# All low parts on VectorE: the split of the weights and of x in a hybrid decoder layer on eight cores

## The chip, the cores and the metric

The kernel runs on 8 cores of one Trainium2 chip. Each core makes its own 128 rows of the output and computes on its own whatever of the other rows these need; the cores exchange nothing. The metric is the time of an execution on the slowest core, in us. The engines of a core are PE (TensorE, matmuls), DVE (VectorE), ACT (ScalarE), POOL (GpSimd) and SP (SyncE, which here only issues transfers). Each has a queue of its own, runs it in order, and waits for others at semaphores.

## The reference

One decoder layer in float32 with three causal token mixers side by side, for x of 1024 x 1024:

```python
h = x @ w_in                  # columns for all mixers, gates and merge gates
A = retention(rotary(q), rotary(k), v)          # 4 heads x 128, group norm
B = gated_delta_net(silu(conv(q, k, v)), beta, g)  # 4 heads x 128, chunks of 64, L2-normed q, k
C = sparse_attention(q, k, v)  # compressed, selected and windowed keys, 8 heads x 64
mix = sum(sigmoid(merge_b) * ((o_b * silu(gate_b)) @ w_branch_b) for b in (A, B, C))
out = layer_norm(ALPHA * x + mix @ w_out + ple)
```

The chunked form of mixer B needs the inverse of a unit lower triangular matrix for each chunk and head. A wrong selection of keys in C would show in the output, so the projections are computed to nearly float32.

## The kernel before, in words

**Split operands.** Every projection multiplies in a float32 form of TensorE that keeps part of the mantissa (fp32r). An operand is therefore split: hi = fp32r(raw), lo = raw - hi, and a product is three matmuls, hi x hi (L818), lo x hi (L819) and hi x lo (L820), summed in PSUM (`acc`). Which operand stands still depends on the group; the same lines serve both. ACT makes every hi by a copy (L1224 for weights, L1214 for x). The lo is a subtract of 128 x 1024 elements with both inputs in SBUF, on POOL (L743 weights, L739 x) or on DVE (L1393 weights, L1383 x).

**Two passes.** Keys and values of 1024 rows are computed in two halves of 512 rows. Their weights come in *shared units* of 256 columns, 1 MB each, `split(u, 0)` and `split(u, 1)` for a unit's two halves: 11 units in the first pass (0 to 10), 14 in the second (11 to 24). x is split by tiles of 128 rows, `xs(half, t)`. Two slots hold raw, hi and lo of a unit; the load of unit u + 2 is issued (mostly from ACT's queue, L1206) when PE has ended unit u. What only a core's own 128 rows need (queries, gates, merge gates, the projections at the end) comes in 74 *own halves* of 512 KB through a ring of seven slots, loaded by SP at L664 and split (`own_split(j)`) four ahead of their use. Three of the seven slots lie in the buffers of x, so a row that writes x_lo from x_raw at L743 or L1393 is a weight's low part too.

**The delta net beside it.** Conv, norm, keys' transposes (`turn`, L1420 on DVE), and per half: norms of k (L1457 to L1464), the triangular inverse of 32 x 32 blocks by substitution (`subst`: pairs of a product, L1482, and a subtract, L1484, on DVE, each waiting for the one before, L1486 at its end), a way through DRAM (`sub_dram`, `inv_dram`), merges of the blocks (L1496), and a recurrence over row tiles t: KS (PE L978, DVE L1504), V (PE L991, ACT L1275), S (PE L1000, DVE L1514). Rotary products run on POOL (L759), their sums on DVE (L1576, L1577). The retention's group norm is L1595 to L1607 on DVE. L1525 to L1561 are conv and norms of q and the output norm of the delta net.

**Order.** A function `plan()` writes one list of events (PLAN) for the whole core, and every engine runs over this list and issues its part of each event. The splits of unit u + 1 stand behind the first part of unit u. The steps of the delta net are put between the parts by estimated times (PAUSES, PART_TIME). So the place of an instruction in its engine's queue is the place of its event, and moving an event's instruction to another engine puts it at that place of the other queue.

**Who made which low part.** `lo_on_pool` gives POOL the second half of every shared unit, both halves of the units in POOL_UNITS = (2, 10, 13, 15, 16, 20), the own halves of even number, and (by a branch of its own) x's tiles of the first four for half 1. DVE had the rest. Two semaphores, `w_split_pool` and `w_split_dve`, count them; PE waits by `LO_COUNT`.

## Time and profile before

| | us |
|---|---|
| median of three runs | 742.05 |
| lowest, highest | 741.58, 746.38 |
| span of the profiled execution, slowest core | 736.1 |
| spans of the eight cores | 697.1 to 736.1 |
| PE busy | 611.8 |
| DVE busy | 408.0 (709 instructions) |
| ACT busy | 283.1 |
| POOL busy | 255.7 (175 instructions) |

The span runs from the first to the last instruction of the slowest core; the profiled execution's own whole time was not recorded, and the three runs are 5.5 to 10.3 us above its span. Times of the rows below are us from the span's start, on core 3. A number in square brackets at the end of a timeline row is the idle time of that engine before the row, and behind the arrow stands what ended it; without brackets there was none to speak of. Consecutive instructions of one line are drawn together as x2, x4 and so on. Durations of an engine's row reach over its overlap with the next one, so two rows may overlap by some 0.1 us.

### The profile page before, as it was taken

The page shows a single profiled execution, that of the slowest core. Times are in us where ns is not written, and L with a number is a line of the kernel's source. Part 1 is how long each engine was busy: PE and PEld are TensorE (multiplying, and loading weights), DVE is VectorE, ACT ScalarE, POOL GpSimd, SP SyncE. Part 2 cuts the span into 40 slices and gives each one's busy share as a digit, 9 for nine tenths or more (in the row PEclk, how much of TensorE's full clock was granted, in tenths as well). Part 3 has the DMA queues.
Part 4 walks back from the last instruction along what each step waited for, and adds up shares of the span by engine and source line. Part 5 has one row for each costly group of instructions (what it writes and reads, how often), then busy time and mean ns, then how long its engine had stood idle before and what let it go on. Part 6 is the DMA issues. An engine that isn't in the chain of part 4 may idle for free.

```text
span 736.1 us, 8749 instructions; the slowest of 8 cores (697.1 to 736.1 us)
## 1 busy us (share of the span) xinstructions
PE 611.8 (83%) x3401; PEld 517.4 (70%) x3401; DVE 408.0 (55%) x709; ACT 283.1 (38%) x406; POOL 255.7 (35%) x175
## 2 busy tenths in 40 slices
PE   2989969993879989996966478877799698999975
PEld 2978858992879868895756366666788356767854
DVE  3166754369932265755249975765344898232154
ACT  4155335315022144325322263552365555323241
POOL 1122116749471022255163254451163474000041
PEclk9999999997889999998987789999888988557578
DMA  8221241235121102131164464555798545000050
GB/s 252 71 100 58 65 142 63 80 119 179 47 68 59 58 11 105 58 115 58 34 178 146 122 196 132 151 171 137 195 298 289 201 142 173 1 0 1 0 172 29
DMA packets 41672, 82.33 MB, mean 112 GB/s; under 512 B 24608, under 2 KB 25632, under 8 KB 38048
## 3 DMA queue, kind: packets, MB, share of 16 engines
q1 hardware_dynamic: 36160, 50.85, 23.0%
q10 hardware_dynamic: 5472, 30.94, 12.6%
q8 instruction: 27, 0.44, 0.2%
q14 instruction: 13, 0.11, 0.0%
HBM read 78.62 MB, written 3.15 MB: 111 GB/s over the span
## 4 chain that ended last, share of the span: by engine, by line
PE 44%; DVE 29%; DMA 12%; issue 6%; ACT 5%; SPq 3%; POOL 1%; ACTq 0%; DVEq 0%; POOLq 0%
DMA w_raw_sb<-units 8%; PE acc L818 8%; PE acc L819 7%; PE acc L820 7%; DVE steps_sb L1484 5%; DVE steps_sb L1482 4%; PE bank_d L1115 3%; DVE w_lo_sb L1393 3%; PE bank_d L1099 3%; PE bank_a L1105 2%; ACT w_hi_sb L1224 2%; DVE mg_sb L1413 2%; SPq L708 2%; PE bank_d L1117 1%; PE bank_a L1068 1%
## 5 line engine op out<-in xcount | busy, mean ns | idle before, releaser
L743 POOL TENSOR_TENSOR w_lo_sb<-w_raw_sb,w_hi_sb 128x1024 fp32r<-128x1024 f32 x52 | 128.7, 2481 | 347.8 <-ACT w_hi_sb L1224 347.8
L818 PE MATMUL acc<-w_hi_sb,x_hi_sb 128*128 128x256 f32 (+2 forms) x378 | 127.8, 338 | 33.1 <-DVE w_lo_sb L1393 32.8
L1224 ACT ACTIVATE w_hi_sb<-w_raw_sb 128x1024 fp32r<-128x1024 f32 x92 | 93.4, 1051 | 121.8 <-DMA w_raw_sb<-units 101.5
L819 PE MATMUL acc<-w_lo_sb,x_hi_sb 128*128 128x256 f32 (+2 forms) x378 | 122.5, 324 | 0.0
L820 PE MATMUL acc<-w_hi_sb,x_lo_sb 128*128 128x256 f32 (+2 forms) x378 | 122.4, 324 | 0.0
L818 PEld LDWEIGHTS acc<-w_hi_sb,x_hi_sb 128*128 128x128 f32 x378 | 81.2, 215 | 38.8 <-issue 21.9
L818 PE MATMUL acc<-x_hi_sb,w_hi_sb 128*128 128x512 f32 (+2 forms) x224 | 89.7, 400 | 13.0 <-DVE w_lo_sb L1393 13.0
L820 PE MATMUL acc<-x_hi_sb,w_lo_sb 128*128 128x512 f32 (+2 forms) x224 | 86.1, 384 | 0.0
L819 PE MATMUL acc<-x_lo_sb,w_hi_sb 128*128 128x512 f32 (+2 forms) x224 | 85.8, 383 | 0.0
L1393 DVE TENSOR_TENSOR w_lo_sb<-w_raw_sb,w_hi_sb 128x1024 fp32r<-128x1024 f32 x40 | 60.0, 1502 | 44.3 <-ACT w_hi_sb L1224 44.0
L820 PEld LDWEIGHTS acc<-w_hi_sb,x_lo_sb 128*128 128x128 f32 x378 | 80.9, 214 | 3.3
L819 PEld LDWEIGHTS acc<-w_lo_sb,x_hi_sb 128*128 128x128 f32 x378 | 81.2, 215 | 2.8 <-issue 0.5
L743 POOL TENSOR_TENSOR x_lo_sb<-x_raw_sb,x_hi_sb 128x1024 fp32r<-128x1024 f32 x16 | 42.0, 2628 | 64.5 <-ACT x_hi_sb L1224 64.4
L818 PEld LDWEIGHTS acc<-x_hi_sb,w_hi_sb 128*128 128x128 f32 x224 | 44.6, 199 | 20.4 <-issue 12.6
L820 PEld LDWEIGHTS acc<-x_hi_sb,w_lo_sb 128*128 128x128 f32 x224 | 44.3, 198 | 7.7
L819 PEld LDWEIGHTS acc<-x_lo_sb,w_hi_sb 128*128 128x128 f32 x224 | 44.5, 199 | 6.9 <-issue 0.5
L1393 DVE TENSOR_TENSOR x_lo_sb<-x_raw_sb,x_hi_sb 128x1024 fp32r<-128x1024 f32 x16 | 24.2, 1512 | 33.2 <-ACT x_hi_sb L1224 32.9
L1484 DVE TENSOR_TENSOR steps_sb<-steps_sb 64x31 f32<-64x31 f32 (+15 forms) x62 | 38.8, 625 | 2.1
L1482 DVE TENSOR_TENSOR steps_sb<-steps_sb 64x31 f32<-64x31 f32 (+15 forms) x62 | 32.3, 522 | 6.2 <-DMA steps_sb<-eye_blocks 4.3
L759 POOL TENSOR_TENSOR rot_tmp_sb<-rot_raw_sb,cos_sin_sb 128x128 f32<-128x128 f32 x64 | 31.3, 527 | 10.9 <-DVE rows_sb L1577 5.1
L1224 ACT ACTIVATE x_hi_sb<-x_raw_sb 128x1024 fp32r<-128x1024 f32 x32 | 32.7, 1051 | 4.9 <-DMA x_raw_sb<-halves 4.3
L1325 ACT ACTIVATE area_sb<-bank_a 128x512 f32<-128x512 f32 (+1 forms) x24 | 13.2, 560 | 52.8 <-PE bank_a L1105 51.8
(316 smaller groups left out, 1062.1 us busy)
## 6 DMA issues: line engine op xcount, KB each, us to landing
w_raw_sb<-units ACTq DMA_DIRECT2D x23, 1024.0 KB, 5.1
w_raw_sb<-halves SPq DMA_DIRECT2D x38, 512.0 KB, 4.7
x_raw_sb<-halves SPq DMA_DIRECT2D x29, 512.0 KB, 4.7
x_raw_sb<-x_t SPq DMA_DIRECT2D x4, 512.0 KB, 11.0
w_raw_sb<-units SPq DMA_DIRECT2D x2, 1024.0 KB, 12.1
x_raw_sb<-x_t ACTq DMA_DIRECT2D x4, 512.0 KB, 6.9
w_raw_sb<-halves ACTq DMA_DIRECT2D x4, 512.0 KB, 3.7
area_sb<-w SPq DMA_DIRECT2D x2, 1024.0 KB, 7.5
```

What stands on the lines that cost most here:

```text
L708: sp.dma_start(kv_c[64 * odd:64 * odd + 64, c, g, :, half * NC // 2:(half + 1) * NC // 2], nsa_dram[c, 64 * g:64 * g + 64, half, odd::2]). ...
L743: pool.tensor_tensor(w_l, w_r, w_h.bitcast(F32), ALU.subtract).then_inc(w_split_pool, 1)
L759: ins = pool.tensor_tensor(rot_tmp[:, n, 2 * j:2 * j + 2], src, cos_sin[:, t:t + 1, f].broadcast_to([P, 2, P // 2]), ALU.mult)
L818: mm(dst, left_hi, right_hi, start=first, stop=False, skip_group_check=True)
L819: mm(dst, left_hi, right_lo, start=False, stop=False, skip_group_check=True)
L820: return mm(dst, left_lo, right_hi, start=False, stop=last, skip_group_check=True)
L1099: mm(bank[:, 0:WINK if q == 2 else HS], nq_t[rows, e % 4], keys, start=True, stop=True).then_inc(d_full, 1)
L1115: mm(bank[:, 0:DH], p_t[:, e % 2, j], vs[:, j, cols], start=j == 0, stop=j == 7)
L1224: act.activation(w_h, w_r, ACT.Copy).then_inc(w_hi_done, 1)
L1393: dve.tensor_tensor(w_l, w_r, w_h.bitcast(F32), ALU.subtract).then_inc(w_split_dve, 1)
L1482: st.chain(dve.tensor_tensor(tmp, sub_a[0:n, j + 1:, j:j + 1].broadcast_to([n, below, width]), sub_t[0:n, j:j + 1, 0:width].broadcast_to([ ...
L1484: st.chain(dve.tensor_tensor(sub_t[0:n, j + 1:, 0:width], sub_t[0:n, j + 1:, 0:width], tmp, ALU.subtract))
```

## The change

Every low part of the weights and of x is now computed by DVE, at the place of its event in the list; POOL keeps the rotary products, masks and a few others. One semaphore, `w_split`, counts all the weights' low parts in the order of the list, and PE waits for the number of its own. The list itself, the loads and ACT's high parts are the same. 72 instructions move: 68 of L743 (52 that write w_lo, 16 that write x's slots of the ring) and 4 of L739.

```diff
--- before.py
+++ after.py
@@ -115,7 +115,6 @@
 PART_TIME = dict(shared=1.3, own=1.15)
 LAST_HEADS = ("ple", 1)
 OT_PART = 2
-POOL_UNITS = (2, 10, 13, 15, 16, 20)
 SPLIT_AHEAD = 4
 
 
@@ -372,12 +371,6 @@
 SPLIT_AT = {ev: n for n, ev in enumerate(SPLITS)}
 
 
-def lo_on_pool(ev):
-
-    return (ev[2] == 1 or ev[1] in POOL_UNITS) if ev[0] == "split" else ev[1] % 2 == 0
-
-
-LO_COUNT = {ev: sum(lo_on_pool(e) == lo_on_pool(ev) for e in SPLITS[:n + 1]) for n, ev in enumerate(SPLITS)}
 GROUP_OF = {}
 for _g, (_n, _half, _what, _us) in enumerate(GROUPS):
     GROUP_OF[_n, _half, _what] = _g
@@ -585,7 +578,7 @@
         const_loaded, x_loaded = sem("const_loaded"), [sem(f"x_loaded{t}") for t in range(HT)]
         w_loaded, own_loaded = [sem(f"w_loaded{i}") for i in range(2)], [sem(f"own_loaded{i}") for i in range(RING)]
         x_hi_done, x_split = sem("x_hi_done"), [sem("x_split0"), sem("x_split1")]
-        w_hi_done, w_split_pool, w_split_dve = sem("w_hi_done"), sem("w_split_pool"), sem("w_split_dve")
+        w_hi_done, w_split = sem("w_hi_done"), sem("w_split")
         half_used, acc_full, acc_free, tail_free = sem("half_used"), sem("acc_full"), sem("acc_free"), sem("tail_free")
         a_full, a_free, d_full, d_free = sem("a_full"), sem("a_free"), sem("d_full"), sem("d_free")
         t_full, t_free_act, t_free_dve = sem("t_full"), sem("t_free_act"), sem("t_free_dve")
@@ -732,16 +725,7 @@
             n_rot = 0
             for ev in PLAN:
                 kind = ev[0]
-                if kind == "xs" and ev[1] == 1:
-
-                    t = ev[2]
-                    pool.wait_ge(x_hi_done, HT + t + 1)
-                    pool.tensor_tensor(x_lo[:, t], x_raw[:, t], x_hi[:, t].bitcast(F32), ALU.subtract).then_inc(x_split[1], 1)
-                elif kind in ("split", "own_split") and lo_on_pool(ev):
-                    w_r, w_h, w_l = weight_slots(ev)
-                    pool.wait_ge(w_hi_done, SPLIT_AT[ev] + 1)
-                    pool.tensor_tensor(w_l, w_r, w_h.bitcast(F32), ALU.subtract).then_inc(w_split_pool, 1)
-                elif kind in ("rot", "rotq"):
+                if kind in ("rot", "rotq"):
                     pool.wait_ge(const_loaded, all_consts)
 
                     g = group_number("rq", 1) if kind == "rotq" else group_number(f"rk{ev[2]}", ev[1], ev[3])
@@ -842,10 +826,7 @@
                 last.then_inc(t_full, 1)
 
             def split_ready(ev):
-                if lo_on_pool(ev):
-                    pe.wait_ge(w_split_pool, LO_COUNT[ev])
-                else:
-                    pe.wait_ge(w_split_dve, LO_COUNT[ev])
+                pe.wait_ge(w_split, SPLIT_AT[ev] + 1)
 
             for ev in PLAN:
                 kind = ev[0]
@@ -1377,20 +1358,20 @@
 
             for ev in PLAN:
                 kind = ev[0]
-                if kind == "xs" and ev[1] == 0:
-                    t = ev[2]
-                    dve.wait_ge(x_hi_done, t + 1)
-                    dve.tensor_tensor(x_lo[:, t], x_raw[:, t], x_hi[:, t].bitcast(F32), ALU.subtract).then_inc(x_split[0], 1)
+                if kind == "xs":
+                    half, t = ev[1:]
+                    dve.wait_ge(x_hi_done, HT * half + t + 1)
+                    dve.tensor_tensor(x_lo[:, t], x_raw[:, t], x_hi[:, t].bitcast(F32), ALU.subtract).then_inc(x_split[half], 1)
                 elif kind == "start":
                     dve.wait_ge(const_loaded, all_consts)
                     dve.memset(g_state, 0.0).then_inc(zeroed, 1)
                 elif kind == "ps":
                     dve.wait_ge(p_hi_done, 1)
                     dve.tensor_tensor(p_lo[:], p_raw, p_hi[:].bitcast(F32), ALU.subtract).then_inc(p_split, 1)
-                elif kind in ("split", "own_split") and not lo_on_pool(ev):
+                elif kind in ("split", "own_split"):
                     w_r, w_h, w_l = weight_slots(ev)
                     dve.wait_ge(w_hi_done, SPLIT_AT[ev] + 1)
-                    dve.tensor_tensor(w_l, w_r, w_h.bitcast(F32), ALU.subtract).then_inc(w_split_dve, 1)
+                    dve.tensor_tensor(w_l, w_r, w_h.bitcast(F32), ALU.subtract).then_inc(w_split, 1)
                 elif kind == "part" and ev[2] == len(GROUPS[ev[1]][3]) - 1:
                     tail(ev[1])
                 elif kind == "conv":
```

Three places of DVE's queue in the program, before and now. In the new program the lines of DVE's code are lower by 19: L1364 and L1374 are the subtracts (L1383 and L1393 before), L1463 and L1465 the steps of the substitution, L1401 the turn, L1495 S and L1485 KS, L1567 the copy at L1586.

The start of the first substitution, with the splits of unit 10. Before:

```order
L1393 TENSOR_TENSOR w_lo_sb<-w_raw_sb,w_hi_sb 128x1024
L1471 SCALAR_TENSOR_TENSOR area_sb<-bank_d,beta_sb,steps_sb 128x128 x16
L1586 COPY steps_sb<-bank_d 128x256
L1482 TENSOR_TENSOR steps_sb<-steps_sb 64x31
L1484 TENSOR_TENSOR steps_sb<-steps_sb 64x31
L1482 TENSOR_TENSOR steps_sb<-steps_sb 64x60
```

Now:

```order
L1374 TENSOR_TENSOR w_lo_sb<-w_raw_sb,w_hi_sb 128x1024 x2
L1452 SCALAR_TENSOR_TENSOR area_sb<-bank_d,beta_sb,steps_sb 128x128 x16
L1374 TENSOR_TENSOR w_lo_sb<-w_raw_sb,w_hi_sb 128x1024 x2
L1567 COPY steps_sb<-bank_d 128x256
L1463 TENSOR_TENSOR steps_sb<-steps_sb 64x31
L1465 TENSOR_TENSOR steps_sb<-steps_sb 64x31
L1463 TENSOR_TENSOR steps_sb<-steps_sb 64x60
```

Unit 10's two subtracts (the second row of L1374, x2) stand ahead of the copy and the first step.

The end of the first substitution, with unit 12 and x's tiles 2 and 3 of half 1 (L1364). Before:

```order
L1482 TENSOR_TENSOR steps_sb<-steps_sb 64x31
L1484 TENSOR_TENSOR steps_sb<-steps_sb 64x31
L1486 COPY steps_sb<-steps_sb 64x1024
L1393 TENSOR_TENSOR w_lo_sb<-w_raw_sb,w_hi_sb 128x1024
L1586 COPY steps_sb<-bank_d 128x256
L1576 TENSOR_TENSOR rows_sb<-rot_tmp_sb 128x4x64
```

Now:

```order
L1463 TENSOR_TENSOR steps_sb<-steps_sb 64x31
L1465 TENSOR_TENSOR steps_sb<-steps_sb 64x31
L1467 COPY steps_sb<-steps_sb 64x1024
L1374 TENSOR_TENSOR w_lo_sb<-w_raw_sb,w_hi_sb 128x1024 x2
L1364 TENSOR_TENSOR x_lo_sb<-x_raw_sb,x_hi_sb 128x1024 x2
L1567 COPY steps_sb<-bank_d 128x256
L1557 TENSOR_TENSOR rows_sb<-rot_tmp_sb 128x4x64
L1558 TENSOR_TENSOR rows_sb<-rot_tmp_sb 128x4x64
```

One subtract has become four, two of w_lo and two of x_lo. Tiles 0 and 1 of x stand likewise ahead of the product of 64x192, in the substitution's last quarter.

Unit 15, in the recurrence of the first half. Before:

```order
L1514 SCALAR_TENSOR_TENSOR steps_sb<-steps_sb,decays_sb,bank_d 128x128 x4
L1504 SCALAR_TENSOR_TENSOR steps_sb<-bank_d,neg_kd_sb,area_sb 128x128 x4
L1425 TENSOR_TENSOR ga_sb<-vs_sb,dt_bias_sb 128x16
L1426 TENSOR_SCALAR gs_sb<-ga_sb 128x16
L1427 TENSOR_TENSOR gy_sb<-ga_sb,gs_sb 128x16
L1514 SCALAR_TENSOR_TENSOR steps_sb<-steps_sb,decays_sb,bank_d 128x128 x4
L1504 SCALAR_TENSOR_TENSOR steps_sb<-bank_d,neg_kd_sb,area_sb 128x128 x4
```

Now:

```order
L1495 SCALAR_TENSOR_TENSOR steps_sb<-steps_sb,decays_sb,bank_d 128x128 x4
L1485 SCALAR_TENSOR_TENSOR steps_sb<-bank_d,neg_kd_sb,area_sb 128x128 x4
L1406 TENSOR_TENSOR ga_sb<-vs_sb,dt_bias_sb 128x16
L1407 TENSOR_SCALAR gs_sb<-ga_sb 128x16
L1408 TENSOR_TENSOR gy_sb<-ga_sb,gs_sb 128x16
L1374 TENSOR_TENSOR w_lo_sb<-w_raw_sb,w_hi_sb 128x1024 x2
L1495 SCALAR_TENSOR_TENSOR steps_sb<-steps_sb,decays_sb,bank_d 128x128 x4
L1485 SCALAR_TENSOR_TENSOR steps_sb<-bank_d,neg_kd_sb,area_sb 128x128 x4
```

The pair of unit 15 stands between the scalars of the decays (L1406 to L1408) and the step S.

## Rows read from the trace of the kernel before

**Rows 1.** The page: busy time of the span; PE and DVE in tenths, 40 slices.

```profile
PE 611.8 (83%) x3401; PEld 517.4 (70%) x3401; DVE 408.0 (55%) x709; ACT 283.1 (38%) x406; POOL 255.7 (35%) x175
...
PE   2989969993879989996966478877799698999975
...
DVE  3166754369932265755249975765344898232154
```

**Rows 2.** Statistics of the tile w_lo_sb on each engine (ns minimum/median/maximum).

```profile
L1393 DVE TENSOR_TENSOR w_lo_sb<-w_raw_sb,w_hi_sb x40: 1161/1225/3394, 11.9 to 724.5; 128x1024 fp32r<-128x1024 f32 x40
...
L743 POOL TENSOR_TENSOR w_lo_sb<-w_raw_sb,w_hi_sb x52: 2344/2419/3356, 12.9 to 718.4; 128x1024 fp32r<-128x1024 f32 x52
```

**Rows 3.** Timeline of DVE, first substitution (start, duration us, ..., idle before).

```profile
153.46 2.33 DVE L1484 TENSOR_TENSOR steps_sb<-steps_sb 64x31 f32<-64x31 f32 x1
...
173.19 2.59 DVE L1484 TENSOR_TENSOR steps_sb<-steps_sb 64x255 f32<-64x255 f32 x1
...
178.31 0.42 DVE L1484 TENSOR_TENSOR steps_sb<-steps_sb 64x256 f32<-64x256 f32 x1
...
179.44 3.37 DVE L1393 TENSOR_TENSOR w_lo_sb<-w_raw_sb,w_hi_sb 128x1024 fp32r<-128x1024 f32 x1
...
185.35 2.48 DVE L1484 TENSOR_TENSOR steps_sb<-steps_sb 64x255 f32<-64x255 f32 x1
...
200.08 1.21 DVE L1393 TENSOR_TENSOR w_lo_sb<-w_raw_sb,w_hi_sb 128x1024 fp32r<-128x1024 f32 x1
```

**Rows 4.** Timeline of POOL in the same stretch.

```profile
173.16 4.83 POOL L739 TENSOR_TENSOR x_lo_sb<-x_raw_sb,x_hi_sb 128x1024 fp32r<-128x1024 f32 x2 [0.27 <-ACT x_hi_sb L1214]
...
179.19 2.53 POOL L743 TENSOR_TENSOR w_lo_sb<-w_raw_sb,w_hi_sb 128x1024 fp32r<-128x1024 f32 x1 [1.20 <-ACT w_hi_sb L1224]
...
181.69 5.86 POOL L739 TENSOR_TENSOR x_lo_sb<-x_raw_sb,x_hi_sb 128x1024 fp32r<-128x1024 f32 x2
```

**Rows 5.** Timeline of PE: the first matmul behind each of nine holes.

```profile
99.99 0.30 PE L841 MATMUL bank_t<-ident_sb,mg_sb 128*128 128x128 f32 x1 [2.62 <-DVE area_sb L1420]
...
182.91 0.55 PE L818 MATMUL acc<-w_hi_sb,x_hi_sb 128*128 128x256 f32 x1 [12.79 <-DVE w_lo_sb L1393]
...
201.43 0.43 PE L818 MATMUL acc<-w_hi_sb,x_hi_sb 128*128 128x256 f32 x1 [2.81 <-DVE w_lo_sb L1393]
...
212.02 0.55 PE L952 MATMUL bank_a<-area_sb,steps_sb 128*128 128x128 f32 x1 [4.54 <-DMA area_sb<-inv_dram]
...
340.01 0.48 PE L841 MATMUL bank_t<-ident_sb,area_sb 128*128 128x128 f32 x1 [5.19 <-DVE area_sb L1464]
...
391.07 0.55 PE L818 MATMUL acc<-x_hi_sb,w_hi_sb 128*128 128x256 f32 x1 [11.85 <-DVE w_lo_sb L1393]
...
417.47 0.79 PE L818 MATMUL acc<-x_hi_sb 128*128 128x512 f32 x1 [9.38 <-DVE x_lo_sb L1393]
...
449.60 0.33 PE L841 MATMUL bank_t<-ident_sb,steps_sb 128*128 128x128 f32 x1 [2.09 <-DVE steps_sb L1543]
...
498.11 0.35 PE L978 MATMUL bank_d<-steps_sb,area_sb 128*128 128x128 f32 x1 [4.79 <-DVE steps_sb L1514]
```

**Rows 6.** Timeline of ACT: high parts of unit 10, unit 15, own half 30.

```profile
152.17 2.01 ACT L1224 ACTIVATE w_hi_sb<-w_raw_sb 128x1024 fp32r<-128x1024 f32 x2 [5.70 <-DMA w_raw_sb<-units]
...
258.40 2.00 ACT L1224 ACTIVATE w_hi_sb<-w_raw_sb 128x1024 fp32r<-128x1024 f32 x2 [4.93 <-DMA w_raw_sb<-units]
...
527.32 1.06 ACT L1224 ACTIVATE w_hi_sb<-w_raw_sb 128x1024 fp32r<-128x1024 f32 x1 [13.25 <-DMA w_raw_sb<-halves]
```

**Rows 7.** Timeline of DVE, the step ahead of PE's L978.

```profile
255.15 1.12 DVE L1514 SCALAR_TENSOR_TENSOR steps_sb<-steps_sb,decays_sb,bank_d 128x128 f32<-128x128 f32 x4 [2.35 <-PE bank_d L1000]
```

**Rows 8.** Timeline of DVE, second substitution.

```profile
409.42 2.38 DVE L1484 TENSOR_TENSOR steps_sb<-steps_sb 64x175 f32<-64x175 f32 x1
```

**Rows 9.** Timeline of DVE, statistics of the retention.

```profile
491.35 2.37 DVE L1601 TENSOR_TENSOR ret_mv_sb<-ret_stats_sb 128x4 f32<-128x4 f32 x1
```

**Rows 10.** Busy us (count) by engine, granted clock, DMA; behind PE's 11.85 hole.

```profile
391.00:409.00 18.00, 15.89 (x105) 15.15 (x105) 17.00 (x31) 6.00 (x10) 5.01 (x2) 0.86 0.27 98
```

## The prediction

> **What bounds the kernel now.** I read the page's busy table first: PE works 611.8 us of the 736.1 us span, DVE's slices stand at 9 in three places only, and at the first two PE's fall to 3 and 4 [rows 1]. So neither engine is the bound throughout; the end is set by PE's work plus 124.3 us in which it has none. Next I took PE's holes, and who ended each, from the timeline [rows 5]: nine of them hold 56.1 us, and eight of the nine were ended by DVE, by a w_lo, an x_lo or a step behind one. The second is the long one: 12.79 us, until DVE's subtract for unit 11. Then I read the tile's statistics [rows 2]: DVE's median subtract takes 1.225 us, POOL's 2.419 us. Last, what DVE does while POOL subtracts [rows 3, 4]. Of the substitution's steps the small one of 64x31 at 153.46 takes 2.33 us, while the one of 64x256 at 178.31, with POOL between two subtracts, takes 0.42; the one at 173.19, beside POOL's pair at 173.16, takes 2.59; and DVE's own subtract at 179.44, beside POOL's of 179.19, takes 3.37 in place of 1.23. So a DVE instruction with SBUF inputs that meets a POOL subtract comes out about 2.1 us long.
>
> **What is removed and added.** 72 subtracts of 2.42 us leave POOL, which nothing waits for elsewhere. 72 of 1.23 us come onto DVE: 88.6 us. In return DVE loses its stalls; I count 32 rows that are 2.1 us long, 67 us. DVE's busy time so rises from 408 to about 429 us, which alone says little. What matters is each hole of PE, by stage, and DVE now waits, in order, for ACT's high parts that only POOL waited for.
>
> *Start to 112 us.* Two stalls in the convolution go (about 3 us with their neighbours), of which 2.0 reaches PE. Two turns (L1420) now stand behind one more subtract each, and PE's transposes wait for the turn (hole of 2.62 at 99.99 [rows 5]; the turn reads PSUM, and I count no stall of its own that goes): 1.1 and 1.2 are lost. **+0.3.**
>
> *First substitution, 150 to 212 us.* Eight DVE rows are long, the first at 153.46 and the last at 185.35 [rows 3]: 8 x 2.1 = 16.9 gone. Against it DVE takes both subtracts of unit 10 before the first step, and must wait for ACT: the second high part ends at 152.17 + 2.01 = 154.18 [rows 6], so the steps start 2.75 later. Then one subtract more for unit 11 (1.23) and, at the step of 64x192, two x_lo of half 1 (2.46). The substitution's last subtract, at 200.08 [rows 3], so starts at 200.1 - 16.9 + 2.8 + 1.2 + 2.5 = 189.7. But PE doesn't get 10 us of this. Its first matmuls after the hole need unit 11 and x_lo of half 1. POOL had x_lo 0 and 1 at 178.0 (173.16 + 4.83) [rows 4]; DVE now starts them at about 180.4 and ends the first at 181.6. PE starts 1.2 us earlier than 182.91, not 10. Between there and 212.02 PE's two holes, 2.8 and 4.54 [rows 5], are both behind the substitution, and go; about 1.8 comes back as a wait for x_lo 2 and 3, which now follow the last step (done near 194.6; POOL's pair was done at 181.69 + 5.86 = 187.6 [rows 4]). **-1.2 - 2.8 - 4.5 + 1.8 = -6.7.** Without the x_lo wait it would be -10; if the waits for ACT and the loads take over fully, -1.
>
> *Unit 15, 252 to 263 us.* This is the new wait. ACT's high parts are made from 258.40 to 260.40, since the load lands at 258.40 [rows 6]. The two subtracts now stand in DVE's queue ahead of the step L1514 that ran at 255.15 [rows 7] and that PE's next L978 waits for. DVE is through at 260.40 + 1.23 = 261.6, L1514 at 262.8 and not 256.3. Behind L978 PE's queue holds the projection's matmuls too, so it stands for 6.5; 0.3 of later holes is filled. **+6.2**, between 4.5 (later holes fill 2) and 6.6. A hole has a second price: in the 18 us behind the 11.85 hole the clock granted is 0.86 of full, a part of them at the lower of its two levels, 1.2 GHz [rows 10]; 0.14 x 18 = 2.5 us is the upper end for that, zero the lower. I take zero, as the unit stands in a chain of small steps with holes of 1 us already.
> The Trainium skill, "TensorE: Matmul & The Clock Gate" (Part 1, the HAM clock gate), says that the clock follows how busy PE has been. By that rule the hole would cost its 2.5 us as well, and the sum would be 2.5 us higher; the row of the 11.85 hole agrees, but no row shows it after a hole of 6.
>
> *Turns at 308 and 320 us.* As in the start: **+2.2.**
>
> *Second boundary, 332 to 340 us.* Two long rows of the rotation sums ahead of L1464 go (4.3), two subtracts of unit 20 come (2.5), and the hole of 5.19 [rows 5] shrinks. **-1.8.**
>
> *Second substitution, 379 to 428 us.* Four rows like 409.42 [rows 8], each 2.05 too long, go; four more subtracts of 1.23 come, the first two on the way to the hole's end at 417.47 [rows 5]: -8.2 + 4.9 = -3.3. Behind it one more stall, of 2.1, stands ahead of PE's next wait, 1.8 of it in PE's hole. **-5.1**; bounds -8.2 and 0 (if ACT's high parts take over).
>
> *428 to 520 us.* L1543 (hole of 2.09 [rows 5]): -2.0. A rotation pair at 472: -1.0. The retention's statistics: L1601 at 491.35 takes 2.37 for four columns [rows 9], L1603 as much; both stand ahead of the L1514 that ends the hole of 4.79 [rows 5]: 4.4 and 1.2 of an x_lo before, less 1.5 for subtracts: -4.1. **-7.1.** The stretch behind is set by the transfers that SP issues, and nothing changes.
>
> *Own half 30, 527 us.* ACT makes the high part at 527.32, idle 13.25 us before it [rows 6]; DVE now waits for it ahead of a norm. PE's projections nearly cover this: **+0.7**, 0 to 3.8. Behind it, to 620, stalls of 1.9 us in all: **-1.9**. From 620 to 700 POOL has no subtract, and nothing changes.
>
> **Sum:** 0.3 - 6.7 + 6.2 + 2.2 - 1.8 - 5.1 - 7.1 + 0.7 - 1.9 = **-13.2**, a span of 722.9. The rest of an execution around the span I take from the medians: 742.05 is 5.95 above the span (the three runs are 741.58 to 746.38). 722.9 + 5.95 = **729**.
>
> **Rivals.**
> 1. *The stalls go, but PE does not get them.* ACT's high parts and the loads are bound to PE's progress in a loop. The first substitution gives 1.2 and no more, the second and the statistics half (3 and 3), the rest as above: -1.2 - 3 - 3 - 1.8 - 2 + 6.2 + 2.2 + 0.7 + 0.3 = -1.6: **740**. For it: ACT waited for a DMA ahead of all three rows of [rows 6]. Against it: in the second substitution high parts are early.
> 2. *Slower: the new wait at unit 15.* If DVE, PE and the loads form a ring there, the next load is released 6.5 later as well, and the following unit's high parts hold DVE again: 6.5 twice, and the clock's 2.5, is 15.5 and not 6.2. With rival 1's small gains (-7.8 without unit 15) the time is +7.7: **750**. It decides from 6.2 + 13.2 = 19.4 us on for such waits, or from 9.4 us where the gains are only halved. Against it: before, PE had half a unit in hand at the same place.
> 3. *The long DVE rows are long for another reason.* Then no stall goes. The added subtracts on PE's path are +6.4 (first substitution), +4.9 (second), +6.2, +2.2, +2.3, +2.5, +2, about +26 less 8 of cover: **760**. The row 178.31 between two POOL rows speaks against it.
> The Trainium skill, "Perfetto Trace Analysis" (Optimizing Scalar/DVE Operations), says that where DVE is saturated some work may be moved off it, even to GpSimd, which speaks against this change in the two substitutions; it adds that the two share a read port, so that this might not help, and with that the rows above agree. By its first half alone the result would be rival 3.
> 4. *More comes.* DVE's earlier ends pull whole loads forward, the first substitution gives 10 and the clock some more: **717**.
> That the change does not do what it says is excluded: DVE's order holds the new subtracts where the plan has them.
>
> **How the numbers follow.** Forecast 0.52, rival 1 0.24, rival 2 0.12, rival 3 0.04, rival 4 0.08. The forecast's own range is 722 to 736 (the bounds above, two or three of them together). The range for 8 in 10 takes in rivals 1 and 4 and half of what lies between 1 and 2: **716 to 746**. About 1% (7.4 us) is what a measurement can tell from no change: faster is below 734.6, which is 0.49 of the forecast's 0.52 and rival 4, with 0.02 of rival 1: 0.59. Slower is above 749.5: half of rival 2 and rival 3 with tails, 0.14. The same: 0.27.
>
> **What would show it.** DVE near 429 us busy, no step above 0.6 us in the first substitution, the median subtract still 1.23. PE's hole near 182 still 10 us or more, ended by an x_lo subtract; that at 212 gone. A new hole of 6 to 7 us ended by L1514 for unit 15. The statistics rows at 0.2. The forecast is wrong if DVE's waits for w_hi hold more than these three places, if the clock behind the new hole falls for long, or if POOL's remaining work (the rotations) gets slower beside a fuller DVE.

## The result, and the profile after

The changed kernel takes **707.12 us** (median of 4 runs, 705.98 to 709.63), the kernel before in the same comparison 743.82 (4 runs). The ratio is 0.951, 95% interval 0.943 to 0.959: faster, by 36.7 us. I forecast 729 and a range of 716 to 746. The sign was right, and the gain 2.8 times my 13.2. In some executions the cores of one die run slower than the others at a lower granted clock; from the profiles of conv_dve, own_dve and u20_dve below, which are of this kind, I use only stretches in which all eight cores agree.

The page of the changed kernel, for its slowest core, core 6 with a span of 704.2 us: busy time, then PE, DVE, POOL and PE's granted clock in 40 slices. Below it the statistics of the tile w_lo_sb on DVE, which stand against [rows 1, 2].

```profile
PE 605.8 (86%) x3401; PEld 512.1 (73%) x3401; DVE 408.3 (58%) x781; ACT 282.0 (40%) x406; POOL 77.4 (11%) x103
...
PE   3999979993999689997988499897898798999974
...
DVE  4167755459843356776249966764748994222165
...
POOL 0000003622440000032410112000000200000000
...
PEclk9999999998899989999998789999999896555589
```

```profile
L1374 DVE TENSOR_TENSOR w_lo_sb<-w_raw_sb,w_hi_sb x92: 1160/1219/2672, 10.5 to 692.8; 128x1024 fp32r<-128x1024 f32 x92
```

DVE makes 92 low parts of w instead of 40, at the same median (1.219 against 1.225 us), and its busy time is 408.3 us against 408.0. I had written 429. With 88.6 us of subtracts added, some 88 us of stalls have gone from DVE, not 67.

The time moved by place. I cut the span of each core at the same matmuls of PE (those that started at the times in the first column, core 3 of the kernel before), and took the mean over the eight cores; "idle" is the time in which PE ran nothing.

| stretch, us | forecast | before (idle, clock) | after (idle, clock) | measured |
|---|---|---|---|---|
| 0 to 150 | +0.3 | 148.7 (21.0, 0.97) | 144.0 (17.9, 0.98) | -4.7 |
| 150 to 255 | -6.7 | 105.4 (21.5, 0.89) | 92.4 (11.7, 0.94) | -13.0 |
| 255 to 300 | +6.2 | 44.6 (2.5, 1.00) | 50.9 (7.0, 0.95) | +6.3 |
| 300 to 340 | +0.4 | 39.8 (5.4, 0.99) | 35.8 (1.7, 1.00) | -4.0 |
| 340 to 450 | -7.1 | 108.9 (30.6, 0.83) | 99.3 (23.0, 0.89) | -9.6 |
| 450 to 530 | -5.1 | 76.3 (13.6, 0.95) | 68.7 (9.3, 1.00) | -7.6 |
| 530 to 620 | -1.2 | 91.6 (11.7, 0.90) | 89.7 (9.5, 0.90) | -1.8 |
| 620 to 700 | 0 | 63.9 (2.9, 0.76) | 77.6 (2.3, 0.61) | +13.7 |
| 700 to the end | 0 | 36.0 (13.4, 0.83) | 34.2 (13.0, 0.87) | -1.8 |

Without the stretch 620 to 700 the mean core gained 36.2 us: 26.7 of PE's holes and 9.5 of shorter matmuls, at a higher granted clock. The stretch 620 to 700 took part of it back. There is no hole in it to speak of, and its length hangs on the clock. Four rows of a view by windows, with busy time of PE, PEld, DVE, ACT and POOL (behind each the number of records, two for a float32 matmul), then the granted clock: cores 3 and 4 of the kernel before, then cores 6 and 5 of the changed one, in that stretch.

```profile
621.00:700.00 79.00, 76.72 (x299) 59.42 (x300) 21.25 (x88) 21.24 (x42) 0.00 (x0) 0.57 0.00 1
...
608.00:662.00 54.00, 50.25 (x298) 39.54 (x299) 21.38 (x88) 20.70 (x42) 0.00 (x0) 0.91 0.00 1
```

```profile
586.00:670.00 84.00, 82.12 (x286) 62.90 (x286) 19.39 (x78) 21.35 (x42) 0.00 (x0) 0.50 0.00 0
...
586.00:640.00 54.00, 48.35 (x292) 37.29 (x291) 22.09 (x83) 22.94 (x45) 0.00 (x0) 0.94 0.03 11
```

PE is nearly always busy in all four. At 0.50 to 0.57, which is all or nearly all at the lower level of 1.2 GHz, it makes 286 and 299 matmul records in 84 and 79 us; at 0.91 and 0.94 it makes 298 and 292 in 54. By core the stretch took 54 to 79 us before and 53 to 87 after. The slowest core pays for it: before, core 3 with 79.2 us there and 656.9 elsewhere; after, core 6 with 85.9 and 618.2. The gain of 38.7 became 31.9 between the two profiled executions.

The profiled execution of the kernel before was lucky in this stretch. In every execution that has both numbers on record, the whole time is 1.7 to 2.2 us above the slowest core's span. So the median of 743.8 stands for a slowest core of some 742 us, and with core 3's 656.9 elsewhere that is an estimate of 85 us in the stretch, as in the changed kernel. This is why the medians differ by 36.7 and not by 31.9.

PE's holes of the changed kernel, core 6, answer to [rows 5]:

```profile
50.49 0.25 PE L903 MATMUL bank_a<-g_log_sb,tri_sb 128*128 128x16 f32 x1 [1.21 <-DVE g_log_sb L1425]
...
176.82 0.55 PE L802 MATMUL acc<-w_hi_sb,x_hi_sb 128*128 128x256 f32 x1 [11.61 <-DVE x_lo_sb L1364]
...
245.07 0.55 PE L959 MATMUL bank_d<-steps_sb,area_sb 128*128 128x128 f32 x1 [4.79 <-DVE steps_sb L1495]
...
326.42 0.33 PE L825 MATMUL bank_t<-ident_sb,area_sb 128*128 128x128 f32 x1 [1.52 <-DVE area_sb L1445]
...
332.39 0.30 PE L825 MATMUL bank_t<-ident_sb,area_sb 128*128 128x128 f32 x1 [3.50 <-ACT area_sb L1236]
...
395.31 0.77 PE L802 MATMUL acc<-x_hi_sb 128*128 128x512 f32 x1 [7.88 <-DVE x_lo_sb L1374]
```

The hole in the first substitution ends with x_lo, as forecast. That its 11.6 us are the length I had forecast is chance: I had it for core 3, where it is 9.7, and over the eight cores it is 9.4 to 11.6 (mean 10.1) after 8.5 to 17.0 (mean 12.8). The hole at 212 has gone, and that of 9.38 at 417 is 7.88. That of the norm of k (5.19 before) is 1.5, with a new one of 3.5 behind it. The new one at 245 is unit 15's, ended by the step S (L1495, before L1514). ACT's and DVE's rows there:

```profile
240.45 2.00 ACT L1205 ACTIVATE w_hi_sb<-w_raw_sb 128x1024 fp32r<-128x1024 f32 x2 [3.18 <-DMA w_raw_sb<-units]
```

```profile
241.53 2.36 DVE L1374 TENSOR_TENSOR w_lo_sb<-w_raw_sb,w_hi_sb 128x1024 fp32r<-128x1024 f32 x2 [4.94 <-ACT w_hi_sb L1205]
...
243.81 1.12 DVE L1495 SCALAR_TENSOR_TENSOR steps_sb<-steps_sb,decays_sb,bank_d 128x128 f32<-128x128 f32 x4
```

DVE waited 4.94 us for the high part, with S behind it.

### The profile page after: what moved, and what is told of

Same layout as the page of the kernel before. It is cut to its first block, busy times and chain, and to the rows that moved or that the text cites. A ratio compares the mean times of both kernels' runs of the same rounds, so it can differ in the third digit from the quotient of the medians.

```text
span 704.2 us, 8749 instructions; the slowest of 8 cores (667.9 to 704.2 us)
## 1 busy us (share of the span) xinstructions
PE 605.8 (86%) x3401; PEld 512.1 (73%) x3401; DVE 408.3 (58%) x781; ACT 282.0 (40%) x406; POOL 77.4 (11%) x103
## 4 chain that ended last, share of the span: by engine, by line
PE 54%; DVE 20%; DMA 11%; ACT 7%; issue 3%; SPq 2%; POOL 1%; ACTq 0%; DVEq 0%; POOLq 0%
PE acc L802 11%; PE acc L804 10%; PE acc L803 10%; DMA w_raw_sb<-units 9%; DVE w_lo_sb L1374 5%; PE bank_d L1096 4%; PE bank_d L1080 3%; ACT w_hi_sb L1205 3%; DVE steps_sb L1465 3%; DVE steps_sb L1463 3%; PE bank_a L1086 3%; DVE x_lo_sb L1374 2%; SPq L701 2%; PE bank_t L825 2%; PE bank_d L1098 1%
## 5 line engine op out<-in xcount | busy, mean ns | idle before, releaser
L1374 DVE TENSOR_TENSOR w_lo_sb<-w_raw_sb,w_hi_sb 128x1024 fp32r<-128x1024 f32 x92 | 112.5, 1252 | 77.1 <-ACT w_hi_sb L1205 76.6
L802 PE MATMUL acc<-w_hi_sb,x_hi_sb 128*128 128x256 f32 (+2 forms) x378 | 125.0, 331 | 29.7 <-DVE w_lo_sb L1374 18.0
L804 PE MATMUL acc<-w_hi_sb,x_lo_sb 128*128 128x256 f32 (+2 forms) x378 | 120.2, 318 | 0.0
L803 PE MATMUL acc<-w_lo_sb,x_hi_sb 128*128 128x256 f32 (+2 forms) x378 | 120.1, 318 | 0.0
L802 PEld LDWEIGHTS acc<-w_hi_sb,x_hi_sb 128*128 128x128 f32 x378 | 79.4, 210 | 35.0 <-issue 17.6
L804 PEld LDWEIGHTS acc<-w_hi_sb,x_lo_sb 128*128 128x128 f32 x378 | 79.2, 210 | 2.8
L743 POOL TENSOR_TENSOR rot_tmp_sb<-rot_raw_sb,cos_sin_sb 128x128 f32<-128x128 f32 x64 | 32.8, 547 | 265.7 <-ACT rot_raw_sb L1129 138.4
L1374 DVE TENSOR_TENSOR x_lo_sb<-x_raw_sb,x_hi_sb 128x1024 fp32r<-128x1024 f32 x32 | 39.5, 1252 | 26.6 <-ACT x_hi_sb L1205 26.2
L802 PEld LDWEIGHTS acc<-x_hi_sb,w_hi_sb 128*128 128x128 f32 x224 | 44.2, 197 | 12.8 <-ACT stage_sb L1160 5.4
L1306 ACT ACTIVATE area_sb<-bank_a 128x512 f32<-128x512 f32 (+1 forms) x24 | 13.4, 562 | 60.5 <-PE bank_a L1086 59.5
L1096 PEld LDWEIGHTS bank_d<-vs_sb,area_sb 128*128 128x128 f32 x128 | 26.7, 317 | 11.7 <-DVE n_max_sb L1649 8.7
L1096 PE MATMUL bank_d<-vs_sb,area_sb 128*128 128x64 f32 x128 | 28.1, 410 | 3.8 <-DVE n_max_sb L1649 1.9
L802 PE MATMUL acc<-x_hi_sb 128*128 128x512 f32 x46 | 21.2, 461 | 8.8 <-DVE x_lo_sb L1374 8.8
L1080 PE MATMUL bank_d<-ks_t_sb,stage_sb 64*128 64x512 f32 x32 | 24.0, 874 | 3.9 <-DVE n_max_sb L1649 3.9
```

What stands on the lines that cost most here:

```text
L743: ins = pool.tensor_tensor(rot_tmp[:, n, 2 * j:2 * j + 2], src, cos_sin[:, t:t + 1, f].broadcast_to([P, 2, P // 2]), ALU.mult)
L802: mm(dst, left_hi, right_hi, start=first, stop=False, skip_group_check=True)
L803: mm(dst, left_hi, right_lo, start=False, stop=False, skip_group_check=True)
L804: return mm(dst, left_lo, right_hi, start=False, stop=last, skip_group_check=True)
L1080: mm(bank[:, 0:WINK if q == 2 else HS], nq_t[rows, e % 4], keys, start=True, stop=True).then_inc(d_full, 1)
L1096: mm(bank[:, 0:DH], p_t[:, e % 2, j], vs[:, j, cols], start=j == 0, stop=j == 7)
```

## The experiments

All times are medians; the kernel before, run beside them, took 743.5 to 746.2. Two theories stood against each other. **A**: the gain is DVE's stalls beside POOL's subtracts. **B**: it is that a low part is ready sooner on DVE, and the long rows of DVE have another cause. Two more questions came from the table: which stalls I had missed, and what the clock in 620 to 700 has to do with the change.

### pool_copy: POOL's work given back

```diff
+ if started and (kind == "xs" and ev[1] == 1 or kind in ("split", "own_split") and was_on_pool(ev)):
...
+         pool.wait_ge(w_hi_done, SPLIT_AT[ev] + 1)
...
+     st.chain(pool.tensor_tensor(blocks, blocks, ones, ALU.mult))
```

> The changed kernel, to which POOL's work is given back as a dummy: at the places of the 72 subtracts POOL multiplies a table of 128x1024 by ones in place (all but the few ahead of the kernel's start event), with two inputs in SBUF; nothing waits for it but POOL's own later work. DVE still makes every low part. Theory A (the gain is DVE's lost stalls): the stalls come back, about 40 of 2.1 us, DVE's busy time rises from 408 to about 480 to 490 us, and since the 88.6 us of subtracts stay on DVE the time goes past the kernel before: 750 to 770. Theory B (the gain is that a low part is ready 1.2 us sooner on DVE, the long rows of DVE have another cause): 707 as the changed kernel, within 1%.

Measured: **808.97 us**, ratio to before 1.090 (1.075 to 1.106). The page's busy times, then steps of the substitution on DVE and POOL's dummies beside them, core 1:

```profile
PE 634.6 (78%) x3401; PEld 532.6 (66%) x3401; DVE 540.7 (67%) x781; ACT 282.8 (35%) x406; POOL 279.5 (34%) x174
```

```profile
170.06 2.04 DVE L1480 TENSOR_TENSOR steps_sb<-steps_sb 64x31 f32<-64x31 f32 x1
...
172.14 0.21 DVE L1482 TENSOR_TENSOR steps_sb<-steps_sb 64x31 f32<-64x31 f32 x1
...
184.65 2.48 DVE L1482 TENSOR_TENSOR steps_sb<-steps_sb 64x252 f32<-64x252 f32 x1
```

```profile
165.28 6.78 POOL L744 TENSOR_TENSOR cos_sin_sb<-cos_sin_sb,tri_sb 128x1024 f32<-128x1024 f32 x2 [10.97 <-ACT w_hi_sb L1222]
...
184.51 2.35 POOL L744 TENSOR_TENSOR cos_sin_sb<-cos_sin_sb,tri_sb 128x1024 f32<-128x1024 f32 x1 [0.17 <-POOL rot_tmp_sb L760]
```

DVE is busy for 540.7 us, 132 more than the changed kernel, with the same instructions. POOL made 71 dummies, so each cost DVE 1.9 us. The step of 64x31 takes 2.04 where a dummy runs and 0.21 right behind it; 64x252 takes 2.48 beside the one at 184.51. Theory B would have left 707. It is excluded, and so is my rival 3. The time is past what I expected of A (750 to 770). I take it that a DVE with all subtracts is seldom idle when POOL comes; no run shows this by itself. DVE's waits for POOL's rotations are no part of it, with 18.2 us against 21.2 in the changed kernel. This agrees with the Trainium skill, "SBUF — State Buffer" (SBUF: two separate sides): VectorE and GpSimd share one pair of ports under a lock that is held for a whole instruction, so one with two SBUF inputs waits until the other has ended.

### shared_dve and own_dve: the change in two parts

```diff
  def lo_on_pool(ev):
-     return (ev[2] == 1 or ev[1] in POOL_UNITS) if ev[0] == "split" else ev[1] % 2 == 0
+     return ev[0] == "own_split" and ev[1] % 2 == 0                                        # shared_dve
+     return ev[0] == "split" and (ev[2] == 1 or ev[1] in POOL_UNITS)                       # own_dve
```

> The kernel before with the 31 shared units' subtracts on DVE; the own halves of even number (37) and x's tiles of half 1 (4) stay on POOL. Theory A (each stage's gain comes from the stalls in that stage, by idle time of PE and by the clock granted behind it): the stretches 50 to 340 as in the changed kernel save the first substitution, where x's four POOL subtracts keep 4 of 8 stalls (5 to 9 us of its 11 gone instead of all), and 417 to 620 as before; with the tail of 620 to 700 as before, 722 to 730 as a whole. Rival (the gain belongs to the whole: POOL free altogether, one semaphore in place of two, or the clock of the run): less than a third of the 36 us, 735 or more.

> The kernel before with only the own halves' 37 subtracts moved to DVE. Theory A: as before up to 391, and from 391 to 620 as in the changed kernel (13 to 15 us shorter on the mean core), with the tail 724 to 732 as a whole. Rival as for the shared half: 735 or more.

Measured: shared_dve **731.35** (ratio 0.979, 0.949 to 1.009), own_dve **728.11**. The whole of shared_dve is 1.4 us above what I expected, and by itself can't be told from no change; the stretches can. By stretches they are the changed kernel where their subtracts stand and the kernel before elsewhere: with the shared units 57.2 us in 50 to 112 (before 62.2, after 57.3), 50.9 in 255 to 300, 35.9 in 300 to 340, and 47.9 in 450 to 498 (before 47.8); with the own halves 62.2, 44.6, 39.9 and 42.0 (after 42.0). So the gain is local to its stalls. Both kernels keep the two semaphores, and the rival that the gain hangs on one semaphore or on a free POOL is excluded with it. Outside 620 to 700 they gained 11.1 and 17.0 on the mean core, 28 together; the 8 us left to 36.2 are put down to x's four subtracts and what they do with the rest: 150 to 212 takes 62.0 us before, 55.7 in shared_dve and 50.8 in the changed kernel. No run moved x's four alone. I had taken x's subtracts on DVE for a loss.

### conv_dve: a path that was not it

```diff
+     if ev[0] == "split" and ev[1] in (3, 4, 5, 6):
+         return False
```

> The kernel before with only units 3 to 6 (four subtracts, in the convolution of the first pass) moved from POOL to DVE. Theory A with the path that I missed (a stalled step of the convolution on DVE holds ACT's silu, behind which the next unit's load stands in ACT's queue): the stretch 50 to 112 takes 57 to 59 us on the mean core in place of 62.2, as in the changed kernel, its loads come 2 to 5 us earlier by 97 us, and nothing else changes: 737 to 741 as a whole. If the clock and not the ring gave that gain: 60 to 62 us in the stretch and 741 to 744.

Measured: 737.28, and **61.9** us in the stretch 50 to 112, against 62.2. The path through silu and the load is not where the 5 us came from. The whole's 6 to 9 us less is not to be read as a gain, as 620 to 700 took 54 to 87 us by core.

### u2_u19_dve and u20_dve: the places that I had missed

```diff
+     if ev[:2] == ("split", 2) or ev == ("split", 19, 1):      # u2_u19_dve
+         return False
+     if ev[:2] == ("split", 20):                               # u20_dve
+         return False
```

> The kernel before with three subtracts moved to DVE: both of unit 2 (POOL's pair ran beside the chain of small decay steps on DVE that ends PE's hole at 50.8) and the second of unit 19 (POOL's rotary products stood behind it in POOL's queue, at 322.69, and DVE's sums, the norm of k and PE's hole at 340 behind them). If these are the two places that I missed: the stretch 50 to 112 takes 58 to 60 us on the mean core in place of 62.2 and the hole at 50.8 is under 1.3; the products end about 3.3 us behind the turn in place of 5.7 and the stretch 300 to 340 takes 38 to 38.7 in place of 39.8 (2.4 less, 1.1 back for the turn). If the gains there come from the conv steps' stalls: 62 and 39.8 or more, as the turn comes later. One look is enough, as the stretches agree within 0.5 us over cores.

> The kernel before with unit 20's two subtracts on DVE: the two stalled rotation sums ahead of the norm (2.51 and 2.56) take 0.43 each, and two subtracts of 1.23 stand there. By my sum the stretch 300 to 340 takes 1.8 us less: 38.0 in place of 39.8. With the part of unit 19 this would give most of the 4.0 us that the changed kernel has gained there. If it is 39.5 or more, the stalls there did not reach PE.

Measured: u2_u19_dve 733.91, u20_dve 740.74 as a whole. In 50 to 112 the first takes **58.5** us: unit 2 alone gives 3.7 of the 4.9 that the changed kernel gained there, 2.5 of them idle time. The first step of the convolution there, DVE of the kernel before and of u2_u19_dve; then PE's matmul behind the decay steps that follow it, kernel before (in the changed one its hole is 1.21, above):

```profile
43.10 2.57 DVE L1411 TENSOR_SCALAR mg_sb<-mg_sb,conv_w_sb 128x512 f32<-128x512 f32 x1
```

```profile
40.44 0.49 DVE L1413 TENSOR_SCALAR mg_sb<-mg_sb,conv_w_sb 128x512 f32<-128x512 f32 x1
```

```profile
53.35 0.25 PE L922 MATMUL bank_a<-g_log_sb,tri_sb 128*128 128x16 f32 x1 [2.54 <-DVE g_log_sb L1444]
```

In 300 to 340 u2_u19_dve takes 38.8 us and u20_dve **37.9**, against 39.8: 1.0 and 1.9 of 4.0. The other 1.1 is open. For unit 20 that is my term of 1.8. Unit 19's part is POOL's queue. POOL and DVE of the kernel before, then of u2_u19_dve:

```profile
320.25 2.47 POOL L743 TENSOR_TENSOR w_lo_sb<-w_raw_sb,w_hi_sb 128x1024 fp32r<-128x1024 f32 x1 [10.08 <-ACT w_hi_sb L1224]
...
322.69 3.39 POOL L759 TENSOR_TENSOR rot_tmp_sb<-rot_raw_sb,cos_sin_sb 128x128 f32<-128x128 f32 x8
```

```profile
320.40 0.69 DVE L1420 TENSOR_TENSOR area_sb<-bank_t,beta_sb 128x512 f32<-128x512 f32 x1
...
326.11 0.43 DVE L1576 TENSOR_TENSOR rows_sb<-rot_tmp_sb 128x256 f32<-128x256 f32 x1 [5.02 <-POOL rot_tmp_sb L759]
```

```profile
314.89 3.54 POOL L761 TENSOR_TENSOR rot_tmp_sb<-rot_raw_sb,cos_sin_sb 128x128 f32<-128x128 f32 x8 [11.04 <-issue]
```

```profile
315.12 0.68 DVE L1422 TENSOR_TENSOR area_sb<-bank_t,beta_sb 128x512 f32<-128x512 f32 x1
...
318.46 0.42 DVE L1578 TENSOR_TENSOR rows_sb<-rot_tmp_sb 128x256 f32<-128x256 f32 x1 [2.66 <-POOL rot_tmp_sb L761]
```

Before, the rotations started where the subtract ended (320.25 + 2.47), and DVE waited 5.02 us for them; without the subtract it waited 2.66. And two stalled sums, before and in u20_dve, where two subtracts stand behind them:

```profile
332.47 2.51 DVE L1576 TENSOR_TENSOR rows_sb<-rot_tmp_sb 128x256 f32<-128x256 f32 x1
...
334.90 2.56 DVE L1577 TENSOR_TENSOR rows_sb<-rot_tmp_sb 128x256 f32<-128x256 f32 x1
```

```profile
331.93 0.41 DVE L1578 TENSOR_TENSOR rows_sb<-rot_tmp_sb 128x256 f32<-128x256 f32 x1
...
332.27 0.41 DVE L1579 TENSOR_TENSOR rows_sb<-rot_tmp_sb 128x256 f32<-128x256 f32 x1
...
332.60 2.35 DVE L1395 TENSOR_TENSOR w_lo_sb<-w_raw_sb,w_hi_sb 128x1024 fp32r<-128x1024 f32 x2
```

### u15_pool, late15, late15_ks: the new wait

```diff
+ if ev[:2] == ("split", 15):
+     held.append(ev)
...
+ while held:                 # behind S in late15, behind KS in late15_ks
+     low_part(held.pop(0))
```

(u15_pool leaves the two on POOL.)

> The changed kernel with unit 15's two subtracts back on POOL (two of 72). Theory A: the hole ahead of the step S and PE's KS in the stretch 255 to 300 (4.5 us of hole more than before, 6.3 us longer on every core) goes; POOL's pair stalls at most one or two DVE rows. The stretch takes 44 to 46 us in place of 50.9; the whole 700 to 703, if the tail's clock is the same. Rival: PE's next wait (the load of the unit after) takes the time over, and the whole stays at 705 to 709.

> The changed kernel with unit 15's two subtracts still on DVE, but issued behind the step S that follows their place. Same theories as for u15_pool: theory A 44 to 46 us in the stretch and 700 to 703 as a whole, a little better than u15_pool as POOL stalls nobody; the rival 705 to 709.

> The changed kernel with unit 15's two subtracts on DVE one step later still, behind KS (which follows S). In late15 the hole moved from S to KS (2.2 us ahead of PE's V in place of 4.6 ahead of KS). If the wait for the load is all there is, the stretch 255 to 300 now takes 44.5 to 45.5 us on the mean core, as with POOL, and the whole 699 to 704. If PE then waits for unit 15's low part itself, 48 or more in the stretch and 705 to 709.

Measured: 703.74, 706.82 and **703.42** (ratios of the last two 0.949 and 0.947, with 0.025 and 0.028 on either side), and in the stretch 255 to 300, where it was 50.9: 45.3, **48.9** and **44.4**. So late15 missed its expectation. The hole had only moved one step on, ahead of V, PE's L972 in core 2:

```profile
244.59 0.55 PE L972 MATMUL bank_a<-steps_sb,area_sb 128*128 128x128 f32 x1 [2.33 <-DVE steps_sb L1492]
```

S is no longer behind the wait, but KS is, and V behind KS. One place further, nothing is, and the stretch is as before the change (44.6). In the whole the last two differ by 3.4 us, within the spread of the stretch 620 to 700.

### late15_fill, late15_fill1, before_fill: the clock in 620 to 700

```diff
+ FILL = 2                                          # 1 in late15_fill1
...
  for j in range(3):
      mm(bank[:, DH:2 * DH], p_t[:, e % 2, 8 + j], vw_t[:, j, cols], start=j == 0, stop=j == 2)
+ for _ in range(FILL):
+     mm(bank[:, 3 * DH:], ident[:], tri[:].rearrange("p n c -> p (n c)")[:, 0:HS - 3 * DH], start=True, stop=True)
```

> late15_ks, to which PE does two more matmuls of 320 columns (float32, identity times a table, into unused columns of the same bank) in each of the eight heads of the sparse attention. They compute nothing that is read. The stretch 620 to 700 of the profile before takes 53 to 87 us by core, with a granted clock from 0.94 to 0.50; the slowest core's time hangs on it. Theory C: with more work of the array in each head the clock returns on every core; the stretch takes 60 to 65 us on every core and the whole 680 to 690. Rival: the clock falls as before, and the whole is 5 to 12 us above late15_ks.

> late15_fill with one filler matmul in each head in place of two. Theory C: the filler costs 0.3 to 0.4 us each while the clock is full, eight of them less is 3 us; if one is enough to bring the clock back, 679 to 682; if not, the low clock returns on some cores and the slowest is 690 to 700.

> The kernel before with the two filler matmuls in each head, and nothing else. If the tail's clock is a matter of its own, independent of where the low parts are made, the stretch 620 to 700 takes 57 to 60 us on every core and the slowest core 715 to 725 in place of 744; the difference to late15_fill (683.8) is then the change with unit 15's wait mended, free of the tail: 33 to 41 us. If the changed order was needed for it, the time stays above 735.

Measured: late15_fill **683.84** (ratio 0.918, 0.895 to 0.940), late15_fill1 **680.3**, before_fill **723.0**. The stretch, with the fillers' time in it, took 62.0 to 65.0 us by core in the first, 57.7 to 65.0 in the second and 63.6 to 66.1 in the third, in place of 53 to 87. So before_fill missed the 57 to 60 that I expected of the stretch, though its whole time came as expected. A filler is dearer than the 0.3 to 0.4 us that I had taken: two of them, at the full clock in late15_fill's core 0, stand from 602.04 to the next matmul at 603.27.

```profile
602.04 1.29 PE L1101 MATMUL bank_d<-tri_sb,ident_sb 128*128 128x320 f32 x4
```

That is 0.6 us each (0.7 where one stands alone), some 10 us for sixteen. The granted clock in 40 slices, late15_fill1 with its busy times, and before_fill:

```profile
PE 582.4 (86%) x3417; PEld 491.1 (73%) x3417; DVE 409.1 (60%) x781; ACT 281.5 (42%) x406; POOL 78.2 (12%) x103
...
PEclk9998997999699999999897889999987979589988
```

```profile
PEclk9999998998879999999796969999988989799997
```

The changed kernel has 6, 5, 5, 5, 5 in the stretch (slices 34 to 38, above); late15_fill1 has 5, 8, 9, 9 and before_fill 7, 9, 9, 9 (both 35 to 38). The filler works without the change too, so this clock is a matter of its own: with the filler's own time paid, the kernel before is 20 us faster on its slowest core. With the filler in both, the change with unit 15 mended is worth 723.0 - 683.8 = 39.2 us, and outside the stretch the mean core gains 38.7 (650.7 to 612.0). The table's 36.2 and unit 15's 6.3 would make 42.5; the rest is spread over stretches that late15_fill's execution took a little longer for, and was not traced. late15_fill1 is the fastest kernel of the study, 63 us below the kernel before.

## Why the prediction was wrong

The sum by place was -13.2, and outside 620 to 700 the mean core gained 36.2. Of the 23 us that it lacks, 13.5 are holes, from stalls and a queue that I had not counted, and 9.5 are the clock, which the sum has at nothing where a hole goes.

**The count of stalls, "I count 32 rows that are 2.1 us long, 67 us".** This step failed. DVE lost 88 us. I had marked a row as long against the shortest of its own shape, with a threshold, so rows with a part of a stall, and shapes of which every row was stalled, dropped out. Laid beside the changed kernel's, row by row, 57 of DVE's rows were held by 0.3 us or more, 89 us in all. Only 25 of them lost more than 1.8 us, the rest a part. 11 of the 57 lie between 530 and 620 (15 us), where the sum has 1.9; but that stretch gained only 1.8, so the count alone would not have given the time.

**"72 subtracts leave POOL, which nothing waits for elsewhere."** Wrong. POOL's rotations stood behind the subtracts in its queue, and DVE's sums behind them: at unit 19 they ended 2.4 us earlier against the turn (3.3 us behind it in place of 5.7), and 1.0 us reached PE, net of the turn. I had followed who waits for the instruction, not who stands behind it.

**Start to 150 us, +0.3, measured -4.7.** Unit 2's pair alone was worth 3.7. I had allowed 2.0 for it and nothing for the clock, and then taken 2.3 for two turns behind a second subtract. The turn's hole on core 3 was 1.63 us after, not 2.62 + 1.2. **The turns at 308 and 320, +2.2**, did not show either: the stretch lost 4.0 us.

**First substitution, -6.7, measured -13.0 to 255.** The stations came as written: a first hole that ends with x_lo, and none at 212. The mis-sized terms were x_lo 2 and 3 (0.8 us of idle time in 183 to 212 where I had 1.8), a first hole 2.8 shorter on the mean core and not 1.2 (my core 3 was one with a hole of average length; they went from 8.5 to 17 us), and the clock.

**The clock, zero on the gain side.** I priced a new hole's clock and left out that of old ones that go. Between 212 and 255 there was no hole to gain, and the stretch fell from 43.4 to 41.7 as the granted clock behind the hole at 212 rose from 0.96 to 1.00. By the table, the clock gave most in 150 to 255 (13.0 us gained, 9.8 of it idle time) and in 450 to 530 (7.6 gained, 4.3 idle).

**Unit 15, +6.2, measured +6.3.** The mechanism, the place and the total held; the division did not. The hole cost 4.5 us, the lower end of my bounds, and the clock behind it (0.95 for 1.00) 1.8, where I had taken zero. The rule of the Trainium skill, "TensorE: Matmul & The Clock Gate" (Part 1), that the clock follows how busy PE has been, which I had set beside my sum at 2.5 us, agrees with this part better than my zero. It does not tell the clock in 620 to 700, where PE is busy throughout at the lower level; there the measurement decides.

**Second substitution and after, -7.1, -5.1 and -1.2, measured -9.6, -7.6 and -1.8.** Right in place and order, the first two short by the clock (0.83 to 0.89, 0.95 to 1.00).

**620 to 700, 0.** I wrote that nothing changes there as POOL has no subtract. It changed by +13.7 on the mean core and +6.7 between the two slowest. The profiled executions of the kernels without filler had one to six of eight cores above 80 us there, and that of the kernel before none, without an order that I can name. But the low clock comes without the change too. In 19 of 21 further executions of the kernel before, the slowest core took 738.3 us or more, which with at most 657.0 elsewhere leaves an estimate of 81 or more for the stretch. Whether the change brings it on more cores is open.

**The 5.95 around the span.** The sum adds 5.95 us to the span to reach the time. Where both are on record the difference is 1.7 to 2.2, so some 4 us of it are the distance between the profiled execution and a median one, and belong to 620 to 700.

**The rivals.** 1 and 2 would have needed the gains to stay with DVE; own_dve and shared_dve show that they arrive where they arise, and rival 2's second wait did not come: 300 to 340 lost 4.0 us. 3 is excluded by pool_copy. 4 (717, chance 0.08) was nearest, as the first substitution gave more than 10 us and the clock some more, and the time still lay below it. That whole loads came forward, its other reason, was not shown.

## What to carry to other kernels

Where an instruction on one engine holds up another engine, as POOL's subtract held DVE for 1.9 to 2.2 us here, count its length on both, and the queue behind it on its own. Price the clock behind a hole with the same sign as the hole, when it goes as when it comes. Before moving an instruction in order onto a busy engine, look for the places where its input is late, and ask which of the steps behind it others wait for. At unit 15 the subtracts had to go behind two of them, as behind one the wait was only passed on (50.9, 48.9 and 44.4 us).

## What the runs showed of the hardware that I had not expected

A stretch in which PE is busy throughout (82.12 of 84 us) can still run at a granted clock of 0.50 from end to end, on five of eight cores, with the last hole above a microsecond ahead of it at 1.9 us. The cores do not differ in the fall. On every core of the kernel before and of the changed one the granted clock fell within 3.2 us of the stretch's start, where PE stands still for 1.5 to 4.4 us; they differ in when it came back. Three rows of a view by windows, core 5 of the changed kernel, then core 6:

```profile
586.00:592.00 6.00, 6.00 (x25) 5.14 (x25) 1.12 (x5) 1.64 (x4) 0.00 (x0) 0.50 0.00 0
592.50:639.50 47.00, 41.85 (x267) 31.96 (x265) 20.46 (x77) 20.30 (x42) 0.00 (x0) 1.00 0.03 9
```

```profile
592.50:639.50 47.00, 47.00 (x147) 32.59 (x146) 13.30 (x52) 11.08 (x25) 0.00 (x0) 0.50 0.00 1
```

Core 5 was at the full clock from 592.1 on and took 53 us for the stretch; core 6 stayed at 0.50 until 670.9 and took 86. One filler matmul of 320 columns in each head, 0.7 us of work that nobody reads, brought the clock back within 23 us on all eight cores, and two within 10.1, in both kernels that have them. The median time fell by some 20 us (703.42 to 683.84 with two, 680.3 with one). What in the stretch brings the clock back on one core and not on another was not tried.
